# Stick-breaking attention: one exp buffer for each entry of a group, and AV matmuls issued one group later

**Profile.** How to read it: one execution, slowest core, us unless ns; L and a number is a source line. 1 busy time by engine, 2 the same in 40 slices (tenths; PEclk the granted TensorE clock), 3 DMA queues, 4 the chain that set the end, 5 groups by cost and what they waited for, 6 DMA issues and landing times.

```text
span 2912.5 us, 39379 instructions; the slowest of 8 cores (2904.1 to 2912.5 us)
## 1 busy us (share of the span) xinstructions
PE 2585.1 (89%) x13632; PEld 1071.6 (37%) x13632; DVE 1034.9 (36%) x1720; ACT 1254.3 (43%) x1665; POOL 69.6 (2%) x88
## 2 busy tenths in 40 slices
PE   3989888788999899999998988878899989999984
PEld 1433222222444344444444323222244434444441
DVE  3223322222435534333433333222234463433434
ACT  3356777786222211111434777878822231111132
POOL 0000000000000000000000000000000000000000
PEclk9998897788999999999999889878899999999997
DMA  6100020001222423340002002000033233331102
GB/s 155 19 11 1 1 30 1 1 1 15 25 35 37 55 33 44 44 66 10 1 3 28 1 1 29 1 1 1 2 36 37 37 44 44 44 44 25 20 30 87
DMA packets 79838, 79.95 MB, mean 27 GB/s; under 512 B 4128, under 2 KB 65696, under 8 KB 79648
## 3 DMA queue, kind: packets, MB, share of 16 engines
q0 software_dynamic: 69696, 60.54, 16.1%
q1 hardware_dynamic: 9952, 16.89, 1.7%
HBM read 129.57 MB, written 8.39 MB: 47 GB/s over the span
## 4 chain that ended last, share of the span: by engine, by line
PE 80%; ACT 8%; DVE 4%; issue 4%; DMA 3%; ACTq 0%; DVEq 0%; SPq 0%; POOLq 0%
PE psb L249 56%; PE psb L256 20%; ACT BW L265 5%; PE psb L252 3%; ACT L265 2%; DMA X<-xT 2%; DMA yT<-BW 2%; DVE BW L281 1%; DVE MIX L268 1%; DVE H L271 1%; DVE BW L278 0%; ACT FW L265 0%; DMA WB<-w_in 0%; DVE MIX L278 0%; DVE BW L268 0%
## 5 line engine op out<-in xcount | busy, mean ns | idle before, releaser
L265 ACT ACTIVATE BW<-psb 128x1024 bf16<-128x1024 f32 (+5 forms) x720 | 606.9, 889 | 186.2 <-PE psb L252 143.6
L249 PE MATMUL psb<-H,MIX 128*128 128x512 bf16 (+1 forms) x3520 | 655.7, 344 | 19.2 <-DVE X L268 18.6
L265 ACT ACTIVATE FW<-psb 128x512 f32<-128x512 f32 (+1 forms) x245 | 125.8, 515 | 812.7 <-PE psb L249 809.3
L249 PEld LDWEIGHTS psb<-H,MIX 128*128 128x128 bf16 x3520 | 299.3, 99 | 367.5 <-issue 47.7
L256 PE MATMUL psb<-BW,CST 128*128 128x512 bf16 (+5 forms) x1360 | 407.5, 419 | 25.7 <-DVE BW L268 25.2
L256 PE MATMUL psb<-MIX 64*128 64x512 bf16 (+5 forms) x1440 | 289.1, 399 | 105.8 <-ACT BW L265 105.5
L268 DVE TENSOR_TENSOR BW<-BW 128x1024 bf16<-128x1024 bf16 (+2 forms) x320 | 195.4, 611 | 477.7 <-ACT BW L265 279.5
L249 PE MATMUL psb<-MIX 128*128 128x512 bf16 (+1 forms) x1760 | 333.5, 337 | 32.4 <-DVE MIX L268 32.0
L268 DVE TENSOR_TENSOR X<-X,psb 128x512 f32<-128x512 f32 (+1 forms) x560 | 309.4, 582 | 118.4 <-PE psb L249 118.1
L249 PE MATMUL psb<-H,WB 128*128 128x512 bf16 (+1 forms) x1600 | 319.6, 349 | 1.3 <-ACT FW L265 1.3
L265 ACT ACT_TABLE_LOAD x201 | 257.9, 1283 | 122.2 <-PE psb L256 79.4
(11 more groups left out here) (45 smaller groups left out, 1149.5 us busy)
## 6 DMA issues: line engine op xcount, KB each, us to landing
MIX<-w_ffn_in POOLq DMA_DIRECT2D x20, 1024.0 KB, 15.8
MIX<-w_ffn_out POOLq DMA_DIRECT2D x10, 1024.0 KB, 23.4
X<-xT SPq DMA_DIRECT2D x4, 2048.0 KB, 36.0
WB<-w_in POOLq DMA_DIRECT2D x8, 1024.0 KB, 21.6
yT<-BW SPq DMA_DIRECT2D x32, 256.0 KB, 2.2
WB<-w_in POOLq DMA_DIRECT2D x12, 512.0 KB, 10.7
WB<-w_out POOLq DMA_DIRECT2D x4, 1024.0 KB, 11.7
BW<-w_in POOLq DMA_DIRECT2D x4, 512.0 KB, 11.6
```

The source lines that it names most:

```text
L249: P.op('pe', lambda e: e.matmul(out, lhsT=lhsT, rhs=rhs, start=start, stop=stop), reads, writes, inc)
L265: P.op('act', lambda e: e.activation(out=out, in_=in_, func=func, **kw), reads, writes)
```

**Starting point.**

| quantity | value |
|---|---|
| time, median of 2 runs (range) | 2932.36 us (2921.42 to 2943.31) |
| profiled execution: time / span | 2914.08 us / 2912.5 us |
| spans of the 8 cores | 2904.1 to 2912.5 us |
| busy in the span: PE / ACT / DVE | 89% / 43% / 36% |
| chain that ended last: PE / ACT / DVE | 80% / 8% / 4% |
| ACT_TABLE_LOAD | 201, mean 1283 ns |

**Reference program.**

```python
D_MODEL = 1024; BATCH = 8; SEQ = 2048; DEPTH = 2; N_META = 16
N_SB_HEADS = 8; SB_HEAD_DIM = 64

def stick_breaking_attention(q, k, v):
    # A[t,s] = beta_ts * prod_{s<j<t} (1 - beta_tj), beta = sigmoid(q.k/sqrt(Dh)), s < t
    ...
        z = jnp.einsum('bhqd,bhkd->bhqk', qb, kb).astype(jnp.float32) * scale
        ...
        log_keep = jnp.where(mask, jax.nn.log_sigmoid(-z), 0.0)
        log_stick = lax.cumsum(log_keep, axis=3, reverse=True) - log_keep
        w = jnp.where(mask, jnp.exp(jax.nn.log_sigmoid(z) + log_stick), 0.0)
        outs.append(jnp.einsum('bhqk,bhkd->bhqd', w.astype(v.dtype), vb))

def hybrid_layer(x, ...):
    h = rms_norm(x, norm1_g)
    q, k, v, u, gate_pre = jnp.split(h @ w_in, ...)
    gates = jax.nn.sigmoid(gate_pre + b_gate)
    a = pool_mixer(u, pool_mix, pool_scale)
    s = stick_breaking_attention(q, k, v)
    x = x + (g_pool * (a @ w_branch_pool) + g_sb * (s @ w_branch_sb)) @ w_out
    gt, up = jnp.split(rms_norm(x, norm2_g) @ w_ffn_in, 2, axis=-1)
    return x + (jax.nn.silu(gt) * up) @ w_ffn_out
```

**Change tried.** Each of the four entries of a group gets a buffer of its own for its exp result, in FW (which attention does not use otherwise), in place of two alternating ones in BW. `post` no longer issues the AV matmuls but puts them on a list; one entry of the list is issued behind each softplus step of the next group, all that is left ahead of the first exp of a group, and the rest at the end of a query tile.

```diff
@@ -192,7 +192,7 @@
         MIX = sb("MIX", 33472, BF16)
         WB = sb("WB", 4 * 2048, BF16)
         CST = sb("CST", 512 + NBAND, BF16)
-        BW = sb("BW", (GATT + 4) * 1024, BF16)
+        BW = sb("BW", 8192, BF16)
         ZER = sb("ZER", 128, BF16)
         PMX = sb("PMX", 512, BF16)
         PSB = [st.enter_context(nc.psum_tensor("psb%d" % b, [128, 1024], F32)) for b in range(4)]
@@ -500,7 +500,7 @@
             PO = 6
             ps_pool[0] = [7]
             SB_S = GATT * 1024
-            SB_W = (GATT + 2) * 1024
+            assert GATT <= 5
             zc = [0]
             wc = [0]
             for i in range(5):
@@ -561,6 +561,11 @@
                             tt('dve', pair(BW, sn, 128, c0), pair(BW, so, 128, c0), pair(BW, gi * 1024, 128, c0),
                                ALU.add, [s_r, sp_r], [('BW', sn, sn + 1024)])
 
+                def wview(gi, nk):
+                    if gi < 4:
+                        return FW[0:nk, gi * 512:(gi + 1) * 512].bitcast(BF16), ('FW', gi * 512, gi * 512 + 512)
+                    return BW[0:nk, 7168:8192], ('BW', 7168, 8192)
+
                 def actop(a):
                     kind, hp, si, gi, r = a['kind'], a['hp'], a['si'], a['gi'], a['r']
                     kb, b0, b1, nk, diag, c0 = geom(si)
@@ -568,31 +573,32 @@
                         act(pair(BW, gi * 1024, nk, c0), pair(PSB[r], 0, nk, c0), AF.Softplus,
                             [psr(2 * r), psr(2 * r + 1)], [('BW', gi * 1024, gi * 1024 + 1024)])
                     else:
-                        par = wc[0] % 2
-                        wc[0] += 1
-                        a['par'] = par
-                        wb = SB_W + par * 1024
-                        act(pair(BW, wb, nk, c0), pair(PSB[r], 0, nk, c0), AF.Exp,
-                            [psr(2 * r), psr(2 * r + 1)], [('BW', wb, wb + 1024)])
+                        wv, w_r = wview(gi, nk)
+                        act(wv.rearrange("p (h c) -> p h c", h=2)[:, :, c0:N], pair(PSB[r], 0, nk, c0), AF.Exp,
+                            [psr(2 * r), psr(2 * r + 1)], [w_r])
+
+                pending = []
 
                 def post(a):
                     if a['kind'] != 'ex':
                         return
-                    hp, si, par = a['hp'], a['si'], a['par']
-                    kb, b0, b1, nk, diag, c0 = geom(si)
-                    wb = SB_W + par * 1024
-                    w_r = ('BW', wb, wb + 1024)
-                    if si == 0:
-                        mm(PS[PO][:, 0:N], ZER[:, 0:128], CST[:, 0:N], True, False, [('ZER', 0, 128), r_cst],
-                           [psr(PO)], False)
-                    last = (si == n - 1)
-                    for hh in range(2):
-                        h = 2 * hp + hh
-                        w_ap = BW[0:nk, wb + hh * 512 + c0:wb + hh * 512 + N]
-                        mm(PS[PO][64 * hh:64 * hh + 64, c0:N], V.ap(kb, h * 64, h * 64 + 64, 0, nk), w_ap,
-                           False, last, [V.r(kb, 0, 512), w_r], [psr(PO)], hh == 1, tp=(0, 64 * hh))
-                    if last:
-                        cp('dve', Q.ap(hp, t0, t1), PS[PO][:, 0:N], [psr(PO)], [Q.r(hp, t0, t1)])
+                    hp, si, gi = a['hp'], a['si'], a['gi']
+
+                    def emit_av():
+                        kb, b0, b1, nk, diag, c0 = geom(si)
+                        wv, w_r = wview(gi, nk)
+                        if si == 0:
+                            mm(PS[PO][:, 0:N], ZER[:, 0:128], CST[:, 0:N], True, False, [('ZER', 0, 128), r_cst],
+                               [psr(PO)], False)
+                        last = (si == n - 1)
+                        for hh in range(2):
+                            h = 2 * hp + hh
+                            w_ap = wv[:, hh * 512 + c0:hh * 512 + N]
+                            mm(PS[PO][64 * hh:64 * hh + 64, c0:N], V.ap(kb, h * 64, h * 64 + 64, 0, nk), w_ap,
+                               False, last, [V.r(kb, 0, 512), w_r], [psr(PO)], hh == 1, tp=(0, 64 * hh))
+                        if last:
+                            cp('dve', Q.ap(hp, t0, t1), PS[PO][:, 0:N], [psr(PO)], [Q.r(hp, t0, t1)])
+                    pending.append(emit_av)
 
                 entries = [(hp, si) for hp in range(4) for si in range(n)]
                 acts = []
@@ -607,10 +613,17 @@
                 for k in range(len(acts)):
                     if k + 2 < len(acts):
                         prep(acts[k + 2])
+                    if acts[k]['kind'] == 'ex' and acts[k]['gi'] == 0:
+                        while pending:
+                            pending.pop(0)()
                     actop(acts[k])
                     post(acts[k])
+                    if acts[k]['kind'] == 'sp' and pending:
+                        pending.pop(0)()
                     if work is not None and acts[k]['kind'] == 'sp' and acts[k]['gi'] % 2 == 0 and work.get(i):
                         work[i].pop(0)()
+                while pending:
+                    pending.pop(0)()
                 if work is not None:
                     while work.get(i):
                         work[i].pop(0)()
```

**Effect.** The kernel now needs 1.6% less time.

The changed kernel takes 0.984 of the time before (95% interval 0.981 to 0.987): medians 2877.41 us after and 2916.97 us before over all executions of that comparison; 2868.1 us for the profiled execution, against 2914.08 us. In some executions the cores of one die ran at a lower clock and took longer; the medians hold them, the ratio does not.

A forecast was written before the change was run, and what follows sets the result against it. It took neither TensorE nor ScalarE as saturated in attention, but bound by handing work over through three score pairs. Gains of 13 and 10 us less 7 us gave some 16 from 2932; expected 2914 us, range 2868 to 2948.

The forecast's parts named there:

- its own sum of 16 us: Whole kernel: 13 us over 90 attention groups plus 10 us at head changes, less 7 us in groups with interleaved projections.
- what remains: Fourth exp of each attention group: 0.14 to 0.5 us no longer gated by AV's end; counted as 0.15 us, 13 us over 90 groups.
- Less clock loss: TensorE in attention: AV work spread into its idle gap may avert part of the low-clock loss; no size of its own.
- The tempting sum: Attention: all 143.6 us of exp's waits for AV would vanish; the prediction declined to count on this.
- two of the deferred AV pairs: TensorE in attention: AV 2 and 3 of the group before stand between score preparations, again ahead of the fourth exp.
- A loss of about 0.3 us in each of the 24 groups with interleaved projections: Attention groups with interleaved projections, fuller on TensorE: each loses about 0.3 us, 7 us over 24 groups.
- 10 us for head changes: Attention, where the head changes: better hiding, some 10 us gained in all.
- The forecast's strongest way to slower: Attention: AV 2 and 3 at low clock delay exp 1 and 2 by about 0.3 us in 90 groups, 27 us, ending at 2959.

**Why the prediction held in its range and was too small in its sum.**

The forecast was 2914 us from 2932, some 18 us less (its own sum of 16 us gives 2916); the kernel takes 0.984 of the time before, some 46 us less by the profiled spans (2912.5 to 2866.6). The median of 2877.41 us lies in the range from 2868 to 2948, near its lower end. Part of that distance is the starting point: 2932 is the median of two executions, and over ten the kernel before takes 2916.97 us. So the range held by its width, and not by the sum in it.

**Main cause: the buffers, not the deferral.** With two exp buffers, the fourth exp of a group could not start before the two AV matmuls of the second (an AV pair) had read theirs. With four buffers, and AV left right behind its exp as before, the kernel took 0.982 of the time before (0.979 to 0.986): the whole gain. With the deferral on top, as in the change, it took 0.984 (0.981 to 0.987), no better; in the last query tile it is 193.0 us with deferral and 189.5 without, at the same mean clock of 0.87. Without deferral that tile and its clock vary (184.2 to 192.6 us, 0.85 to 0.92, over 8 cores and two layers; 192.8 to 193.1 us with it), and why is open. Deferral without more buffers was not tried: the deferred AV matmuls would read a buffer that is already overwritten.

**Two parts of the gain.** When filler matmuls, which serve nothing, in TensorE's idle gap brought the granted clock of the last tile to 0.97 in all three kernels, that tile took 184.1 us before, 178.2 after and 178.8 with the buffers alone. So 5.3 to 5.9 us of the tile, 0.31 to 0.35 us for each of 17 groups, is the shorter path, about one AV pair (0.33 to 0.41 us). The wait at the fourth exp shows it directly: in the mean of all groups it fell from 0.69 us to 0.42 and 0.41, by 0.27 to 0.28. Without filler the change gains 9.6 us there (202.6 to 193.0) as the clock rises from 0.82 to 0.87. The difference of 3.7 us goes with the clock; with the buffers alone the tile gains 13.1 us, and 7.8 go with the clock. An estimate for all 90 groups at 0.27 to 0.35 us is 24 to 31 us of path, out of 40 us that attention lost (545.2 to 525.0 us a layer, mean of the cores).

**The step that failed** is the size of "what remains": the prediction saw that the fourth exp would no longer wait for AV, put 0.14 to 0.5 us on it (its row shows 0.51; no row shows 0.14), and then counted 0.15 us a group, 13 us. It measured 0.27 to 0.35 us a group at equal clock, about twice that. "Less clock loss" was named but got no number; it is part of what is missing. Its reason, AV work spread into TensorE's idle gap, is not borne out either: with the AV matmuls left in their place the clock rose as much, from 0.82 to 0.87.

**What was right.** The tempting sum, all 143.6 us of exp's waits for AV, did not come: new waits for scores took most of its place (14.4 us of 23.1 in the last tile). It was also right that two of the deferred AV pairs would stand among the score preparations of the exp steps (the matmuls that each exp waits for) and take back what the other two gave up: at equal clock the tile takes 178.2 us with deferral and 178.8 without. Issued all at the first softplus step instead, none stands there, and the kernel takes 0.971 of the time before (0.965 to 0.977), with a typical group of 10.17 us, close to the 10.1 us of ScalarE's own work.

**What was wrong beside it.** A loss of about 0.3 us in each of the 24 groups with interleaved projections did not come: those groups went from 13.02 to 12.71 us, mean of the cores. Nor did 10 us for head changes come as a term of their own: the 24 groups that hold one shortened by 0.51 us each, the 64 others of the 512-query tiles by 0.46. The gain is spread over all these groups. The forecast's strongest way to slower, deferred AV matmuls running at the low clock, is half there: a mean AV matmul of the last tile went from 387 to 430 ns, but the score matmuls with the triangle and the sum went from 451 to 421, and there are 264 of these to 136. The delay did not come: the mean waits ahead of the second and third exp went from 0.65 us a group to 0.42 in the last query tile.

**Still open**: 7.7 us of the 45.9 lie outside attention, in unchanged stages. In the mean of the cores these stages took 1819.3 us before and 1814.0 after; over the seven profiled kernels, whose code there is the same, they took 1813.6 to 1824.4 us (1819.3 with the buffers alone). So this part isn't shown to come from the change.

The Trainium skill, in "Perfetto Trace Analysis", section "Optimization Strategy", reads the same gap that repeats on the engine that should be saturated as a possible sign of too little buffer space for the next tile. The trace agrees: 0.51 us ahead of the fourth exp in a typical group fell to 0.16 to 0.20 with four buffers at equal clock.

**What to carry to other kernels.**

Free the buffer before you move the work: where a wait names a consumer that reads a rotating buffer, run the kernel with more buffers and nothing else. When consumer work is then deferred, put it where its engine really idles, not among the producer's next steps; here that was worth another 1.3% or so (0.984 to 0.971), path and clock together. To part path from clock, bring the clock to the same level in both kernels with filler and compare again.

**What the hardware showed that was not expected.**

Work that serves nothing made the kernel faster. Idle gaps of TensorE of about 1.6 us in most groups of 12 us went with a granted clock of 0.82, a mean of the levels 1.2 and 2.4 GHz; four filler matmuls in that gap (1.04 us in a group) raised it to 0.97 and took 18.5 us off a tile of 202.6 us, 9%, while TensorE ran 68 more matmuls. The Trainium skill, in "TensorE: Matmul & The Clock Gate", section "A second HAM failure mode: psum-queue depth-cycling", tells of short idle times between groups of matmuls that, in another kernel, make the clock go up and down. The trace agrees, with gaps of 1.6 us at most in the groups of the kernel before and 1.7 us after. The shorter path went with a higher clock as well: 5.9 us at equal clock became 9.6, and 5.3 became 13.1 with the buffers alone.
